# x in column halves on two queues, two weight pieces ahead of the tables, one low half moved up, three stores on SP

### Which function is being tuned?

```python
def first_block(x, norm1_g, w_in, ret_norm_g, sb_norm_g, w_out, norm2_g, w_gate, w_up, w_down, final_g):
    for l in range(DEPTH):
        h = rms_norm(x, norm1_g[l])
        proj = h @ w_in[l]
        rq, rk, rv, rg, sq, sk, sv = jnp.split(proj, IN_SPLITS, axis=-1)
        ret = chunk_retention(apply_rotary(to_heads(rq, N_RET_HEADS)),
                              apply_rotary(to_heads(rk, N_RET_HEADS)),
                              to_heads(rv, N_RET_HEADS))
        ret = from_heads(head_group_norm(ret, ret_norm_g[l])) * jax.nn.silu(rg)
        sb = stick_breaking(to_heads(sq, N_SB_HEADS), to_heads(sk, N_SB_HEADS), to_heads(sv, N_SB_HEADS))
        sb = from_heads(head_rms_norm(sb, sb_norm_g[l]))
        x = x + jnp.concatenate([ret, sb], axis=-1) @ w_out[l]
        h = rms_norm(x, norm2_g[l])
        x = x + (jax.nn.silu(h @ w_gate[l]) * (h @ w_up[l])) @ w_down[l]
    return rms_norm(x, final_g)
```

### What does the change do?

- x is loaded in column halves: columns 0 to 511 on SP, 512 to 1023 on ScalarE's queue, behind the identity and the gains. TensorE transposes the first half's groups, waits for the second half, and transposes the rest.
- Of the two matmuls that TensorE does on zeros at the start, the second has 256 columns.
- Pieces 3 and 4 (the fourth and fifth) are issued ahead of the tables.
- ScalarE and VectorE do quarters 1 to 3 together, ahead of groups 2 and 3 of x; slot 0 is given free before the low halves of these groups.
- Low half 15 is moved ahead of the head scaling of the retention half of y (block 1).
- `second()` comes half a piece later, in both blocks.
- At the end VectorE scales three quarters of the result and SP stores them; ScalarE does one.

```diff
@@ block.sync
-                sp.dma_start(x[:, t, :], x_in[t * P:(t + 1) * P, :]).then_inc(x_loaded, 16)
+                sp.dma_start(x[:, t, 0:512], x_in[t * P:(t + 1) * P, 0:512]).then_inc(x_loaded, 16)
...
             sp.dma_start(raw[:, 2, :], weights[2]).then_inc(raw_full[2].sem, 16)
+
+            def next_piece(q):
+
+                sp.wait_ge(split_ready.sem, q - RING + 1)
+                sp.dma_start(raw[:, q % RING, :], weights[q]).then_inc(raw_full[q % RING].sem, 16)
+
+            next_piece(RING)
+            next_piece(RING + 1)
             sp.dma_start(gain2[:, :, :], gains2).then_inc(gain2_loaded, 16)
             for dst, src in loads:
                 sp.dma_start(dst, src).then_inc(consts_loaded, 16)
...
-            for q in range(RING, PIECES):
-
-                sp.wait_ge(split_ready.sem, q - RING + 1)
-                sp.dma_start(raw[:, q % RING, :], weights[q]).then_inc(raw_full[q % RING].sem, 16)
-
-            for n in range(2):
-                sp.wait_ge(out_ready, n + 1)
-                sp.dma_start(out[0, 0:P, n * 512:(n + 1) * 512], fin[:, 0, n * 512:(n + 1) * 512])\
-                    .then_inc(out_stored, 16)
+            for q in range(RING + 2, PIECES):
+                next_piece(q)
+
+            for j in range(3):
+                t, n = j // 2, j % 2
+                sp.wait_ge(out_ready, j + 1)
+                sp.dma_start(out[0, t * P:(t + 1) * P, n * 512:(n + 1) * 512],
+                             fin[:, t, n * 512:(n + 1) * 512]).then_inc(out_stored, 16)
@@ out_product
+                            if (j, n, t) == (0, 1, 0):
+                                second()
...
-                        if (j, n) == (0, 0):
-                            second()
@@ block.tensor
-            for _ in range(2):
-                nc.tensor.matmul(bank(PROJ), xf[:, 0, 0:P], xf[:, 0, :], start=True, stop=True)
+            for n in (512, 256):
+                nc.tensor.matmul(bank(PROJ)[:, 0:n], xf[:, 0, 0:P], xf[:, 0, 0:n], start=True, stop=True)
...
-            pe.sem_inc(x_ready.sem, 4)
+            pe.sem_inc(x_ready.sem, 2)
...
-                    norm1(L, (0, 1, 2, 3))
+                    norm1(L, (0, 1))
+                    pe.wait_ge(x_rest_loaded, 16 * NT)
+                    pe.sem_inc(x_ready.sem, 2)
+                    norm1(L, (2, 3))
@@ block.scalar
             act.dma_start(gain1[:, :, :], gains1).then_inc(gain1_loaded, 16)
+            for t in range(NT):
+                act.dma_start(x[:, t, 512:1024], x_in[t * P:(t + 1) * P, 512:1024]).then_inc(x_rest_loaded, 16)
...
-                    quarter_highs(1, 2)
-                    norm_operand(L, 0, 0, (2,))
-                    quarter_highs(3)
-                    norm_operand(L, 0, 0, (3,))
+                    quarter_highs(1, 2, 3)
+                    norm_operand(L, 0, 0, (2, 3))
                     quarter_highs(4, 5, 6, 7)
...
-            for n in range(2):
-                half = fin[:, 1, n * 512:(n + 1) * 512]
-                nc.scalar.activation(half, half, ACT.Copy, scale=rms[:, 1:2]).then_inc(out_ready_act, 1)
-                act.wait_ge(out_ready_act, n + 1)
-                act.dma_start(out[0, P:SEQ, n * 512:(n + 1) * 512], half).then_inc(out_stored, 16)
+            half = fin[:, 1, 512:1024]
+            nc.scalar.activation(half, half, ACT.Copy, scale=rms[:, 1:2]).then_inc(out_ready_act, 1)
+            act.wait_ge(out_ready_act, 1)
+            act.dma_start(out[0, P:SEQ, 512:1024], half).then_inc(out_stored, 16)
@@ block.vector
-                    quarter_lows(1)
+                    quarter_lows(1, 2, 3)
                     operand_out(L, 2, 2, 4)
-                    quarter_lows(2)
-                    operand_low(L, 2, xh[:, 4:6, :], xl[:, 4:6, :])
-                    quarter_lows(3)
                     operand_out(L, 3, 3, 6)
-                    operand_low(L, 3, xh[:, 6:8, :], xl[:, 6:8, :])
                     v.wait_ge(quarter_split, 4)
                     v.sem_inc(split_ready.sem, 1)
+                    operand_low(L, 2, xh[:, 4:6, :], xl[:, 4:6, :])
+                    operand_low(L, 3, xh[:, 6:8, :], xl[:, 6:8, :])
...
                 refine(L, 2, stat[:, 24:32], stat[:, 32:40], stat[:, 32:40], stat[:, 40:48])
+                split_low(L, 15)
...
-                split_low(L, 15)
                 split_low(L, 16)
...
-            for n in range(2):
-                half = fin[:, 0, n * 512:(n + 1) * 512]
-                nc.vector.tensor_scalar(half, half, rms[:, 0:1], None, ALU.mult).then_inc(out_ready, 1)
+            for j in range(3):
+                t, n = j // 2, j % 2
+                half = fin[:, t, n * 512:(n + 1) * 512]
+                nc.vector.tensor_scalar(half, half, rms[:, t:t + 1], None, ALU.mult).then_inc(out_ready, 1)
```

More of the change, by code:

```diff
@@ L289, in build @@
         bias_in, bias_ready, merged_ready = S["bias_in"], S["bias_ready"], S["merged_ready"]
+        x_rest_loaded = ctx.enter_context(nc.semaphore("x_rest_loaded"))
         x_loaded = ctx.enter_context(nc.semaphore("x_loaded"))
```

### What does the profiler show before the change?

The page is one execution under the profiler, slowest core; times in us unless marked ns, Lnnn a source line. Parts: engine busy times, 40 slices in busy tenths (PEclk is TensorE's granted clock), DMA queues, the critical chain, the costliest instruction groups (busy, mean ns, idle before and its releaser), DMA issues.

```text
span 1633.1 us, 18624 instructions
## 1 busy us (share of the span) xinstructions
PE 1586.4 (97%) x7684; PEld 1310.3 (80%) x7684; DVE 1068.1 (65%) x1336; ACT 771.1 (47%) x870; POOL 30.2 (2%) x24
## 2 busy tenths in 40 slices
PE   8999999999999999899999999999999999999997
PEld 5888888888788888778887788888778887788886
DVE  5677556676775567865557775557875556775655
ACT  5645444456554445454345354444554445354443
POOL 0000000001000000000020000000000020000000
PEclk9999999999999999999999999999999999999999
DMA  8425555554355554443544355554543543355551
GB/s 301 174 80 211 191 188 181 180 181 155 129 188 191 188 182 178 157 172 137 135 138 153 120 189 182 186 199 155 189 172 140 147 139 140 122 205 191 181 193 65
DMA packets 53955, 273.78 MB, mean 168 GB/s; under 512 B 18672, under 2 KB 19312, under 8 KB 21872
## 3 DMA queue, kind: packets, MB, share of 16 engines
q1 hardware_dynamic: 40352, 268.31, 46.1%
q10 hardware_dynamic: 13520, 4.29, 1.9%
HBM read 271.53 MB, written 1.05 MB: 167 GB/s over the span
## 4 chain that ended last, share of the span: by engine, by line
PE 88%; DVE 5%; ACT 4%; issue 2%; DMA 1%; ACTq 0%; SPq 0%; DVEq 0%; PEldq 0%
PE psum L371 26%; PE psum L373 25%; PE psum L372 25%; PE psum L411 4%; PE psum L741 1%; PE psum L735 1%; DVE wl L1149 1%; PE psum L465 1%; PE psum L712 1%; ACT wh L820 1%; PE psum L694 1%; DMA raw<-in_weights 1%; DVE xf L1162 1%; ACT xh L825 1%; DVE xl L1168 0%
## 5 line engine op out<-in xcount | busy, mean ns | idle before, releaser
L1149 DVE TENSOR_TENSOR wl<-raw,wh 128x2048 fp32r<-128x2048 f32 x250 | 573.5, 2297 | 288.8 <-ACT wh L820 285.8
L820 ACT ACTIVATE wh<-raw 128x2048 fp32r<-128x2048 f32 x250 | 476.8, 1910 | 438.5 <-PE psum L373 430.5
L371 PE MATMUL psum<-wh,xh 128*128 128x512 f32 (+1 forms) x1632 | 650.9, 399 | 20.6 <-ACT work L854 8.6
L373 PE MATMUL psum<-wh,xl 128*128 128x512 f32 (+1 forms) x1632 | 635.3, 389 | 0.0
L372 PE MATMUL psum<-wl,xh 128*128 128x512 f32 (+1 forms) x1632 | 634.3, 389 | 0.0
L371 PEld LDWEIGHTS psum<-wh,xh 128*128 128x128 f32 x1632 | 308.7, 189 | 96.3 <-issue 33.6
L373 PEld LDWEIGHTS psum<-wh,xl 128*128 128x128 f32 x1632 | 308.2, 189 | 63.9
L372 PEld LDWEIGHTS psum<-wl,xh 128*128 128x128 f32 x1632 | 309.2, 189 | 58.2
L1271 DVE COPY arena<-psum 128x512 f32<-128x512 f32 (+1 forms) x116 | 72.0, 649 | 133.5 <-PE psum L411 132.7
L371 PE MATMUL psum<-wh,ah 128*128 128x512 f32 (+1 forms) x360 | 140.7, 391 | 5.5 <-ACT arena L854 3.1
L373 PE MATMUL psum<-wh,al 128*128 128x512 f32 (+1 forms) x360 | 139.4, 387 | 0.0
(11 more groups left out here) (154 smaller groups left out, 1029.8 us busy)
## 6 DMA issues: line engine op xcount, KB each, us to landing
raw<-in_weights SPq DMA_DIRECT2D x250, 1024.0 KB, 4.8
arena<-in_rpb ACTq DMA_DIRECT2D x32, 96.0 KB, 8.1
raw<-in_weights SPq DMA_DIRECT2D x8, 256.0 KB, 6.4
x<-in_x SPq DMA_DIRECT2D x2, 512.0 KB, 4.3
arena<-in_table_decay SPq DMA_DIRECT2D x1, 512.0 KB, 9.0
work<-in_masks SPq DMA_DIRECT2D x1, 512.0 KB, 8.2
work<-in_g_mid SPq DMA_DIRECT2D x1, 512.0 KB, 9.4
work<-in_g_final ACTq DMA_DIRECT2D x1, 512.0 KB, 3.3
```

Source lines behind the costliest of these rows:

```text
L371: nc.tensor.matmul(dst, lh, right(wh, slot), start=start, stop=False)
L373: return nc.tensor.matmul(dst, ll, right(wh, slot), start=False, stop=stop)
L820: nc.scalar.activation(wh[:, slot, :], raw[:, slot, :], ACT.Copy).then_inc(high_ready.sem, 1)
L1149: nc.vector.tensor_tensor(wl[:, slot, :], raw[:, slot, :], wh[:, slot, :].bitcast(F32), ALU.subtract).then_inc(split_ready.sem, 1)
```

### How fast was the old version?

| what | value |
|---|---|
| median of 3 runs | 1634.6 us |
| the profiled execution's own time | 1634.82 us |
| its span in the profile | 1633.1 us |
| TensorE (PE) busy | 1586.4 us, 97% |
| VectorE (DVE) busy | 1068.1 us, 65% |
| ScalarE (ACT) busy | 771.1 us, 47% |
| share of the chain that ended last | PE 88%, DVE 5%, ACT 4%, issue 2%, DMA 1% |
| stretch 10 to 16 us | DMA share 1.05, 405 GB/s; PE busy 4.83 of 6.00 us |
| stretch 16 to 23 us | DMA share 1.08, 370 GB/s; PE busy 7.00 of 7.00 us |
| stretch 23 to 27 us | DMA share 1.01, 420 GB/s; PE busy 0.18 of 4.00 us |
| stretch 27 to 31 us | granted TensorE clock 0.61 (1.00 in its neighbours) |

### What happened to the run time?

About level: a run takes 0.47% less time than it did.

The kernel after takes 1626.76 us (median of 5 runs, 1625.98 to 1627.73), the kernel before, run beside it, 1634.94 us (1632.98 to 1635.52). The ratio is 0.9953, with a 95% interval of 0.9941 to 0.9964: faster by 8.2 us. The profiled execution took 1626.76 us, with a span of 1625.0 us where the one before took 1634.82 us, with a span of 1633.1.

What follows compares the result with a forecast made beforehand. TensorE was taken as the bound, so only its few idle places could move the end: start 4.5, block 1 2.2 and end 0.5 us sum to 7.2, taking 1634.6 to 1627.4 us, between 1624.6 and 1630.6.

Steps and rivals of the forecast that it cites:

- The wait for piece 3: Start: with piece 3 issued ahead of the tables, ScalarE's 2.76 us wait for its transfer goes.
- half of 1.4 us for the clock: Start: TensorE idles nearer 2 us than 4.00 and may keep its clock; 0.7 us counted of 1.4 us.
- Half of x on a queue of its own brings everything forward by about 1.0 us: Start: the chain begins with 4.78 us for all of x; loading half separately brings everything behind forward about 1.0 us.
- The reordered quarters leave ScalarE about as much to do: Start: ScalarE's work before the copy out of the bank stays about the same; given as reason for the 1.0 us.
- Nothing downstream gives the start's gain back: Whole kernel: nothing downstream gives the gains back, as the weight stream follows TensorE; no size of its own.
- its strongest way to be wrong: Start: x's second half lands only near 12 us, delaying TensorE's first unit and squares over 4.5 us; kernel takes 1636 us.
- Low half 15 (forecast 1.1 us in each of two layers): Block 1: moved up, low half 15 is ready early and TensorE's 1.1 us wait in each layer goes, 2.2 us.
- Block 2 unaffected: Block 2: the same shift of the transposes falls into slack there; no gain or loss counted.
- The third store on SP: End: the last store goes out near 1629.45 us instead of 1629.96, worth 0.5 us.
- start term: Start: 2.76 us for piece 3, 1.0 for half of x and 0.7 for the clock, 4.5 us together.
- store term: End: 0.5 us from a third store on SP.
- block 1 term: Block 1: 2.2 us from TensorE's waits for low half 15 in two layers.

### Why was the prediction right, and where its steps were not?

The time was forecast as 1627.4 us, between 1624.6 and 1630.6, and measured as 1626.76 us, 8.2 us below the kernel before. That it came so close is partly luck: two of its terms were right in their mechanism, two brought nothing, and errors of more than 1 us each cancelled. The main cause of the gain is two waits of TensorE that were taken away. Each was isolated by a kernel that changed only that: issuing weight pieces 3 and 4 ahead of the tables took the kernel from 1634.03 to 1630.56 us (ratio 0.9977), and low half 15 moved up together with the later `second()` took it from 1634.03 to 1630.69 us (ratio 0.9979). The rest of the change adds next to nothing to these, by the leads of the profiles: 0.76 us from the order of the quarters, -1.03 from the halves of x, and at most 0.1 from the stores. (The weights come in pieces of 1 MB, numbered from 0; a unit is 512 columns of a result, and takes two pieces. The lead is how much earlier the same instruction starts than in the kernel before, in one profiled execution of each.)

**The wait for piece 3 (forecast 2.76 us, and half of 1.4 us for the clock): the mechanism right, the sum right by luck.** Before, piece 3 was issued behind 2.4 MB of tables and took 9.18 us to land, ScalarE waited 2.76 us for it ahead of the copy that frees a bank, and TensorE stood idle for 4.00 us. With the order of the transfers alone changed, TensorE waited 1.11 us there and everything behind was 3.53 us earlier. The forecast for these two terms was 2.76 + 0.7 = 3.46 us, but the 3.53 are made up otherwise: the second unit began 3.06 us earlier and the clock gave back 1.41 us, and then the wait for piece 5 took 0.94 us away. The clock was kept in full, not by half: behind the wait of 4.00 us it was at half speed (1.2 GHz), behind the wait of 1.11 us at full speed (2.4 GHz).

**Half of x on a queue of its own brings everything forward by about 1.0 us: wrong, in sign.** Put back to a whole x on SP, with all else of the change kept, the work behind the start came 1.03 us earlier (lead 4.29 us instead of 3.26) and the kernel took 1625.09 us (1624.7 to 1627.18, which overlaps with the runs of the change). The gain did not come; the size of the loss is known only roughly, as the leads of two profiles with the same start differ by up to 0.7 us. From issue to landing, by the page of the profile after (out<-in, engine, operation, KB each, us):

```profile
raw<-in_weights SPq DMA_DIRECT2D x8, 256.0 KB, 8.0
...
x<-in_x SPq DMA_DIRECT2D x2, 256.0 KB, 3.6
x<-in_x ACTq DMA_DIRECT2D x2, 256.0 KB, 7.5
```

Before, the two loads of whole rows of x took 4.3 us, and the quarters of the first pieces 6.4 us. The first half lands 0.7 us sooner, but the second half, issued behind the identity and the gains and beside 2 MB of quarters, takes 7.5 us and the quarters 8.0. TensorE, which works in program order, stood for 4.58 us ahead of the second half's transposes with the first half done, began its first unit at 12.69 us instead of 10.30, and did so at half clock. That was the danger which the forecast named as its strongest way to be wrong, near 12 us for the second half; it came at about 11 us, and it cost 1 us and not more, because a good part of the lost time had been a wait anyway (with x whole TensorE waits 1.58 us ahead of the second unit, with the halves not at all). What is left is piece 5, which holds the third unit in both kernels and reaches ScalarE at 34.47 us instead of 33.46. The quarters land later, so SP comes to the later pieces and the tables later and issues piece 5 0.35 us later; the other 0.66 us are a longer transfer, whose cause is open. That the quarters on SP became slower too (8.0 us instead of 6.4) agrees with the Trainium skill, page DMA: Bandwidth & Descriptors, section Issuing engines are not separate DMA queues: transfers that several engines issue run on the same 16 DMA engines and interleave, and a second issuer saves only the issue time.

**The reordered quarters leave ScalarE about as much to do: too low, as far as is known.** With x whole the lead at the start is 4.29 us, with only the pieces reordered 3.53; so the quarters' order, together with the shorter second matmul on zeros, is worth 0.76 us by difference; it wasn't run alone, and the difference is no larger than the scatter of a start. ScalarE's square root of the norm bears it out: it starts at 20.85 us in the new order with x whole, and at 21.40 to 21.73 us in the four profiles with the old order. The three parts add up to what the kernel after shows: 3.53 + 0.76 - 1.03 = 3.26 us, where 4.5 us were forecast for the start.

**Nothing downstream gives the start's gain back: wrong, by about half a microsecond.** Issued behind the tables, piece 5 takes the place of piece 3: it leaves at 24.53 us and reaches ScalarE at 34.47 us, which puts the third unit's start at 37.10 us. With piece 5 ahead of the tables as well TensorE got from its transposes to its products in 0.79 us and not 1.33, so it costs 0.54 us (0.94 in the kernel with the order of pieces 3 and 4 alone). That kernel took 1627.46 us, no less; in its profiled execution the first unit ran longer at the low clock and took 0.66 us back, and what the median would gain stays open.

**Low half 15 (forecast 1.1 us in each of two layers): the mechanism right, the size too small.** TensorE waited for the low half of weight piece 15 of each layer of block 1, which VectorE made behind its work on y; the change makes it first, and `second()`, the transposes of y, half a piece later. The pair of moves gave 1.67 us in layer 0 and 1.78 us in layer 1 when done alone, and 1.76 and 1.83 us within the change: 3.6 us where 2.2 were forecast. The wait that TensorE's list of waits gave, 1.11 us, was only a part of the standstill: from the last product ahead of the transposes to the first behind them it was 2.76 us and became 1.02, 1.74 us less. Unhindered, a product takes 0.23 us and these transposes 0.79 us by the starts, so the standstill was 0.33 us ahead of the transposes, where the list has 0.17, and 1.41 us behind them, where it has 1.11. The Trainium skill says, on the page Perfetto Trace Analysis, section Tensor Engine Instruction, that TensorE's end times in a profile are estimates; here a product that steps by 0.23 us is listed with 0.39 us, and two idle places look smaller than the starts show. Both moves are needed. With the low half moved up and `second()` left in place TensorE waited 1.8 us in each layer for y instead, and the kernel took 1635.19 us against 1634.03: y comes 1.6 us later because of the low half, and only the later transposes hide that.

**Block 2 unaffected: right.** With the pair alone the lead was 3.39 us at the end of block 1 and 3.27 us near the end of block 2 (at 1609 us).

**The third store on SP (forecast 0.5 us): wrong.** The lead is 8.00 us at 1609 us and 8.1 at the end of the span, so the end gave at most 0.1 us. The last store was issued some 0.5 us earlier in its place (1621.4 us of 1625.0, before 1629.96 of 1633.1), but the four stores together are 1 MB, which moved at about 380 GB/s, 2.8 us of full DMA engines in both orders, and the first store was not moved: it goes out 4.5 us before the end in both.

**What the forecast did not have:** 1.15 us in block 2, which is not the change's doing. It is the clock, as the last section shows. 3.26 + 1.76 + 1.83 + 1.15 + 0.1 is the 8.1 us between the two spans. The 8.2 us between the medians hold a part of that scatter too: against the 1634.03 us of 25 further runs of the kernel before the change gains 7.3 us. So the forecast time came close although its start term was 1.2 us too high and its store term 0.4 us too high or more, because its block 1 term was 1.4 us too low and the clock added 1.15 us.

### What carries over to other kernels?

- When transfers are put in a new order, ask which one now stands where the late one stood: here the wait went from piece 3 to piece 5, and 0.54 us of the gain with it.
- While the DMA engines were full, splitting a transfer over a second queue brought its second part late (7.5 us) and the transfers beside it too (8.0 us instead of 6.4); work that needs both parts in program order started later. At the end of this kernel the stores kept the DMA engines full in the same way, and issuing the last one 0.5 us earlier gave at most 0.1 us.
- When an instruction of an engine is moved up, everything behind it comes later by its length (here y by 1.6 us); the consumer of that has to be moved as well, or the wait only changes its place. Measure a standstill by the starts of the instructions around it, not by the idle times in the list.
- Before a difference of about 1 us between two profiles is given to a change, look at a third profile with the same code at that place: here two equal starts differed by 0.7 us.

### What did the runs show of the hardware?

The same wait does not always cost the same. In block 2 TensorE waits for a copy of ScalarE in all these kernels, 4.01 us before and 4.04 us after the change, and the clock falls to half behind the wait. From the first product behind the wait to the transposes, with the same work between, it was 670.86 - 662.54 = 8.32 us in the profile before and 662.85 - 655.69 = 7.16 us in the one after; over the profiles of all seven kernels it was 7.04 to 8.35 us, behind waits that were all 4.0 us long. The granted clock in stretches of 2 us (length and PE busy, clock, DMA share, GB/s), before:

```profile
662.00:664.00 2.00, 1.46 (x4) 0.50 0.92 389
664.00:666.00 2.00, 2.00 (x6) 0.50 0.16 66
666.00:668.00 2.00, 2.00 (x6) 0.50 0.00 0
668.00:670.00 2.00, 2.00 (x9) 0.90 0.00 0
```

and after, with the stretches set to the same place:

```profile
655.16:657.16 2.00, 1.47 (x6) 0.95 0.94 397
657.16:659.16 2.00, 2.00 (x6) 0.50 0.15 57
659.16:661.16 2.00, 2.00 (x8) 0.69 0.00 0
661.16:663.16 2.00, 2.00 (x12) 1.00 0.00 0
```

After the change the clock still stood at 1.00 when the products began, fell later and was back sooner. It is not tied to the change: the kernel with only the low half moved up, which does nothing for block 2, took back 1.3 us at the same place and 1.0 us behind the next long wait (2.24 us, near 910 us); the kernel with x whole took back 1.2 and 1.1 us, while the kernel with the pair and the one with piece 5 first took back neither. This agrees with the Trainium skill, page TensorE: Matmul & The Clock Gate, section What's actually happening, by which the number of matmuls at the low clock varies from execution to execution of the same kernel. Two such places, each worth about 1 us, are as much as the spread of the runs (1625.98 to 1627.73 us after the change), so the lead of one profile in block 2 says nothing of a change in block 1.
